# Layer 0 latent projections of a two-layer trunk: value tiles ahead of key columns, norm statistics and silus at other places, other slots for the modulation pieces

## The chip, the cores and the metric

One Trainium2 chip, 8 cores, all of them running the same program on their own part of the batch; no core waits for another. The metric is the device time of one execution in microseconds (us), which is that of the slowest core. A core has the engines PE (TensorE: matmuls), ACT (ScalarE: activations and copies), DVE (VectorE: elementwise work), POOL (GpSimd) and SP (SyncE); in this kernel POOL and SP only issue DMAs. Each engine runs its own list of instructions in order and waits for the others by semaphores.

## The reference

Two transformer layers are applied to a batch of context tokens and to two sequences of latent tokens. Layer 0, to which the change belongs, is:

```python
proj = h @ w_in                                  # 5 column blocks of 512: a|gate (2), q, k, v
z = a * sigmoid(gate)                            # conformer convolution, 31 taps, 512 channels
conv_out = silu(layer_norm(depthwise_conv(z) + conv_b, ln_g, ln_b))
q, k = axial_rope(q), axial_rope(k)              # latent tokens only
k_all, v_all = concat(k, cache_k), concat(v, cache_v)
o = rms_norm(diff_attention(q, k_all, v_all, lam), subln_g) * (1 - lam_init)
mixed = concat(conv_out, o) @ w_out
x = x + g1 * rms_norm(mixed)                     # sh1, sc1, g1, sh2, sc2, g2 = silu(cond) @ mod_w + mod_b
x = x + g2 * rms_norm(ffn(rms_norm(x) * (1 + sc2) + sh2))
```

Each core works on 1024 context tokens (two groups of 512, called group 0 and 1) and on 512 latent tokens that it owns with their surroundings (group 2), and it needs keys and values of all 1024 latent tokens of its sequence.

## The kernel before

All activations lie transposed: channels on the 128 partitions, 512 tokens along the free axis. A column of a projection is eight matmuls of 128x128 by 128x512 that add up in one bank of PSUM. There are eight banks (`ps0` to `ps7`). Each tile of PSUM or of a small scratch rotation is taken by name: `bank(key, pool)` goes round a pool of banks and waits until the earlier holder of that bank is marked free; `TD` (four tiles of 128x512 for DVE), `TA` (three for ACT), `SQ` (four) and `XB0` (two) are such rotations. `pull(generator, n)` advances a side stream by n steps, so that its instructions lie between those of the main stream. The order of the instructions of each engine is thus written out by hand, in one program for each engine (`pe_program`, `act_program`, `dve_program`, `pool_program`, `sp_program`).

Weights stream through a ring in SBUF that holds three pieces of 4096 columns (1 MB as stored). POOL issues the pieces in the order of the `plan` calls; piece i waits until the pieces whose place it takes are used up.

The stretch that the change touches, in the order of the program:

- The context attention of layer 0 (16 steps, `p0_...`) ends. SP has issued the load of the rotary tables (`rope`, four DMAs) once the last normed tile of the other latent tokens is computed (`("aT", "t", 7)`).
- The key stage: eight key columns `kS` n (column n // 2 of latent half n % 2). For each, PE computes the column, ACT copies it to bf16 (`swap_in`), PE multiplies the copy by a permutation (`swap`), and DVE makes three passes (`roped`: times cosine, times sine, sum); the first and second pass give back the banks of column and swap. Beside it runs the layer norm of the convolution of the two context groups: ACT makes the inputs of its sums (`ln_in`), PE sums them over channels (`ln_sums`), DVE makes mean, variance and the centred tiles (`ln_stats`, seven passes), ACT the root (`ln_root`), DVE the scaling (`ln_scaled`, four passes, each into a `TD` tile), ACT the silu that gives back this tile (`ln_silu`). The last two heads of the context attention are turned here too (`turned`, `p0_in`).
- The value stage: eight value tiles `vS` t, copied out by ACT alone.
- The convolution stage: for each of four channels a and gate columns, for 512 and for 30 halo tokens (`aS`, `gS`); ACT takes the sigmoid, DVE the product.
- Four query columns `qS`, roped as the keys. Then the output projections of groups 0 and 1 (`mixed_out`), whose sums of squares (`sum_part`) need ACT's copies and squares.
- The latent attention, 80 units u (`s0_scores`, `s0_out`). In a unit lie steps of the convolution taps, of the norms of groups 0 and 1 (`both`), of the twelve modulation pieces of layer 1 (`mod_piece`, every sixth unit from 4 on), and every tenth unit from 16 on a head is turned. A modulation piece and a turned head use the same bank, `ps6`: the piece gives it back by an addition on DVE, the head by `s0_in` on ACT.

Of the kernel before, what the change touches and what calls it, by code (L numbers as in the profile page):

```python
# [112 lines left out]
def build_program():  # L113
# [232 lines left out]
    for what in (3, 4, 0, 1, 2):  # L346
        plan(("in", 2, what), 4096, win_d[what])
# [22 lines left out]
    NORM_UNITS = 22  # L370


    def pe_program(e):
# [261 lines left out]
        wv = piece(("in", 2, 3), 512)  # L635
        sums = chain(ln_sums(0, ALL), ln_sums(1, ALL))
        for n in range(8):
            c, t = n // 2, n % 2
            bk = bank(("kS", n), ALL)
            h_proj(bk, ("kS", n), wv, c * 128, *latent(t), 0, 512, *([("used", ("in", 2, 3))] if n == 7 else []))  # L640
            if n:
                swap(("kS", n - 1), 512, XB0, ALL)
            if n < 2:
                turned(("O", 0, 14 + n), ALL)
            pull(sums, 2 if n else 0)
        swap(("kS", 7), 512, XB0, ALL)
        pull(sums, 2)
        wv = piece(("in", 2, 4), 512)
        for t in range(8):
            hn, h = latent(t // 4)  # L650
            bk = bank(("vS", t), ALL)
            v_proj(bk, ("vS", t), wv, 0, 512, hn, h, (t % 4) * 128, *([("used", ("in", 2, 4))] if t == 7 else []))
        for i in range(2):
# [76 lines left out]
        for u in range(80):  # L730
            if u + 2 < 80:
                s0_scores(u + 2)
            if u % 6 == 4 and u < 72:
                mod_piece(1, u // 6, (6,))
# [219 lines left out]
    def act_program(e):  # L954
# [237 lines left out]
        ins = chain(ln_in(0), ln_in(1))  # L1192
        for n in range(8):
            swap_in(("kS", n), 512, XB0)
            if n < 2:
                p0_in(14 + n)
            if n == 6:
                ln_root(0)
            pull(ins, 2)
        silus = ln_silu(0)  # L1200
        for t in range(8):
            copy_out(vS[:, t, :, 0:128], PS[("vS", t)].rearrange("p (h e) -> p h e", h=4), ("vS", t), ("vS", t, "kept"))
            if t == 2:
                ln_root(1)
            pull(silus, 1 if t >= 4 else 0)
# [5 lines left out]
        pull(ln_silu(1), 4)  # L1211
# [184 lines left out]
    def dve_program(e):  # L1396
# [274 lines left out]
        e.memset(vS[:, :, :, 128:130], 1.0).then_inc(*DVE_DONE.mark("vones2"))  # L1671
        w.wait_ge(*ready(("rope", 0)))
        for n in range(8):
            c, t = n // 2, n % 2
            roped(("kS", n), 512, rope0[t][0], rope0[t][1], kS[:, c, t * 512:(t + 1) * 512])
            if n in (3, 7):
                ln_stats(n // 7)
        ln_scaled(0)
# [12 lines left out]
        ln_scaled(1)  # L1691
# [10 lines left out]
        for u in range(80):  # L1702
# [3 lines left out]
            if u % 6 == 4 and u < 72:  # L1706
                mod_piece(1, u // 6)
                if u // 6 == 3:
# [444 lines left out]
```

## Time and profile before

| what | value |
|---|---|
| median of 3 runs | 1369.76 us (1369.38 to 1375.0) |
| the profiled execution, its own time | 1365.43 us |
| its span, slowest core (3) | 1363.7 us |
| spans of the 8 cores, 0 to 7 | 1363.4, 1354.0, 1358.1, 1363.7, 1362.4, 1358.0, 1354.7, 1361.8 us |
| mean granted TensorE clock | 0.946 to 0.956 of full |
| PE busy on core 3 | 1215.1 us, 89% of the span |
| DVE, ACT busy | 526.9 us (39%), 624.0 us (46%) |

The span runs from a core's first instruction to its last; the execution's own time is 1.7 us longer than the longest span. Busy time of PE is that of pipelined matmuls, whose ends are modelled, so the start of the next row is a better measure than the end of a row.

### The profile page before, as it was taken

The page shows a single profiled execution, that of the slowest core. Times are in us where ns is not written, and L with a number is a line of the kernel's source. Part 1 is how long each engine was busy: PE and PEld are TensorE (multiplying, and loading weights), DVE is VectorE, ACT ScalarE, POOL GpSimd, SP SyncE. Part 2 cuts the span into 40 slices and gives each one's busy share as a digit, 9 for nine tenths or more (in the row PEclk, how much of TensorE's full clock was granted, in tenths as well). Part 3 has the DMA queues.
Part 4 walks back from the last instruction along what each step waited for, and adds up shares of the span by engine and source line. Part 5 has one row for each costly group of instructions (what it writes and reads, how often), then busy time and mean ns, then how long its engine had stood idle before and what let it go on. Part 6 is the DMA issues. An engine that isn't in the chain of part 4 may idle for free.

```text
span 1363.7 us, 20877 instructions; the slowest of 8 cores (1354.0 to 1363.7 us)
## 1 busy us (share of the span) xinstructions
PE 1215.1 (89%) x7322; PEld 600.7 (44%) x7322; DVE 526.9 (39%) x1079; ACT 624.0 (46%) x1181; POOL 93.5 (7%) x178
## 2 busy tenths in 40 slices
PE   2599988889989999999899999968788899999995
PEld 1234443333445444444344454424445365555543
DVE  1232575750853343012256212355675511012248
ACT  2254675536765744211146448547496511221132
POOL 1000001000000000000101101101000010000000
PEclk9999999999979999999999999969897999999998
DMA  9839857263667363441557748535403054324313
GB/s 177 172 56 246 168 101 133 35 121 55 111 114 128 60 108 64 83 78 31 85 93 118 134 98 161 95 78 91 79 1 63 1 99 65 61 48 74 64 34 132
DMA packets 38005, 126.62 MB, mean 93 GB/s; under 512 B 7696, under 2 KB 10896, under 8 KB 31376
## 3 DMA queue, kind: packets, MB, share of 16 engines
q0 software_dynamic: 27104, 103.43, 44.7%
q1 hardware_dynamic: 10800, 21.85, 5.3%
q8 instruction: 62, 1.02, 0.3%
q14 instruction: 39, 0.32, 0.1%
HBM read 217.16 MB, written 11.53 MB: 168 GB/s over the span
## 4 chain that ended last, share of the span: by engine, by line
PE 75%; DVE 8%; DMA 6%; ACT 5%; issue 4%; SPq 0%; DVEq 0%; ACTq 0%; POOLq 0%
PE ps L397 36%; PE ps L502 15%; PE ps L465 5%; PE ps L596 4%; PE ps L403 3%; PE ps L392 2%; DVE s_tdve L1412 2%; PE ps L697 2%; DMA s_x<-xp 2%; DMA s_ring<-modw 2%; DVE s_x L1414 1%; PE ps L685 1%; PE ps L716 1%; PE ps L412 1%; PE ps L815 1%
## 5 line engine op out<-in xcount | busy, mean ns | idle before, releaser
L397 PE MATMUL ps<-s_h,s_ring 128*128 128x512 bf16 (+1 forms) x2736 | 566.9, 366 | 11.7 <-ACT s_h L979 6.6
L397 PEld LDWEIGHTS ps<-s_h,s_ring 128*128 128x128 bf16 x2736 | 266.7, 98 | 295.8 <-issue 29.3
L1569 DVE TENSOR_TENSOR s_r<-s_tact,ps 128x512 bf16<-128x512 f32 (+1 forms) x114 | 72.5, 636 | 363.8 <-PE ps L397 335.2
L502 PE MATMUL ps<-s_r,s_ring 128*128 128x512 bf16 (+1 forms) x912 | 187.2, 361 | 4.9 <-DMA s_ring<-w_down 4.3
L1099 ACT ACTIVATE s_tact<-ps 128x512 f32<-128x512 f32 (+1 forms) x132 | 73.8, 560 | 227.4 <-PE ps L397 225.8
L983 ACT ACTIVATE s_m<-ps 128x512 f32<-128x512 f32 (+2 forms) x128 | 70.4, 551 | 149.1 <-PE ps L502 74.4
L502 PEld LDWEIGHTS ps<-s_r,s_ring 128*128 128x128 bf16 x912 | 89.1, 98 | 95.2 <-issue 9.0
L392 PE MATMUL ps<-s_sqr,s_ones 128*128 128x512 bf16 (+1 forms) x200 | 72.5, 400 | 29.4 <-ACT s_sqr L961 28.4
L961 ACT ACTIVATE s_sqr<-s_m 128x512 bf16<-128x512 f32 (+1 forms) x104 | 60.5, 593 | 72.1 <-DVE s_m L1577 65.1
L465 PE MATMUL ps<-s_h,s_ring 128*128 128x512 bf16 (+1 forms) x384 | 89.0, 380 | 2.3 <-ACT s_m L983 1.1
L961 ACT ACTIVATE s_sqr<-s_x 128x512 bf16<-128x512 f32 (+1 forms) x96 | 56.3, 606 | 60.3 <-DVE s_x L1414 36.4
L1412 DVE SCALAR_TENSOR_TENSOR s_tdve<-s_m,s_mpar,s_rstd 128x512 f32<-128x512 f32 (+1 forms) x96 | 67.3, 701 | 42.2 <-ACT s_rstd L972 42.0
L1001 ACT ACTIVATE s_m<-ps 128x512 bf16<-128x512 f32 x112 | 64.2, 596 | 41.3 <-PE ps L685 26.9
L1001 ACT ACTIVATE s_r<-ps 128x512 bf16<-128x512 f32 (+1 forms) x112 | 58.6, 565 | 23.5 <-PE ps L815 22.0
L1404 DVE SCALAR_TENSOR_TENSOR s_tdve<-s_x,s_mpar,s_rstd 128x512 f32<-128x512 f32 (+1 forms) x88 | 60.2, 721 | 20.8 <-ACT s_rstd L972 13.9
L1908 POOL DMA_DIRECT2D s_ring<-w_gu x66 | 34.9, 530 | 472.1 <-PE ps L397 197.4
L1414 DVE TENSOR_TENSOR s_x<-s_x,s_tdve 128x512 f32<-128x512 f32 (+1 forms) x96 | 62.2, 648 | 10.0
L979 ACT ACTIVATE s_h<-s_tdve,s_mpar 128x512 bf16<-128x512 f32 (+1 forms) x88 | 59.6, 698 | 8.0 <-DVE s_tdve L1404 7.7
L596 PE MATMUL ps<-s_r,s_diag 128*128 128x512 bf16 x248 | 59.6, 394 | 0.0
L465 PEld LDWEIGHTS ps<-s_h,s_ring 128*128 128x128 bf16 x384 | 38.0, 102 | 45.5 <-issue 12.2
L412 PE MATMUL ps<-s_sc,s_ring 128*128 128x2 bf16 x768 | 23.0, 164 | 38.2 <-ACT s_sc L1130 15.5
L1577 DVE TENSOR_TENSOR s_m<-s_m,ps 128x512 f32<-128x512 f32 (+1 forms) x48 | 30.7, 642 | 63.3 <-PE ps L502 61.1
(125 smaller groups left out, 1069.9 us busy)
## 6 DMA issues: line engine op xcount, KB each, us to landing
s_ring<-w_gu POOLq DMA_DIRECT2D x66, 512.0 KB, 5.9
s_ring<-modw POOLq DMA_DIRECT2D x24, 1024.0 KB, 9.3
s_ring<-w_down POOLq DMA_DIRECT2D x48, 352.0 KB, 4.8
s_ring<-w_in POOLq DMA_DIRECT2D x10, 1024.0 KB, 10.7
s_ring<-w_out POOLq DMA_DIRECT2D x8, 1024.0 KB, 9.2
s_x<-xp SPq DMA_DIRECT2D x2, 2048.0 KB, 24.4
s_ring<-w_q POOLq DMA_DIRECT2D x4, 1024.0 KB, 9.2
yT<-s_x SPq DMA_DIRECT2D x16, 256.0 KB, 2.0
```

The source lines that it names most:

```text
L392: e.matmul(bk[:, 0:W], ones_t[:, :], SQ[(key, "sq", c)][:, 0:W], start=c == 0, stop=c == 7).then_inc(*PE_DONE.mark(*ev))
L397: m = e.matmul(out, wv[:, k, c0:c0 + 128], h[:, k, s0:s0 + W], start=k == 0, stop=k == 7)
L465: m = e.matmul(bk[:, 0:W], wv[:, k, (c % 4) * 128:(c % 4 + 1) * 128], hT[:, g, k, 0:W], start=k == 0, stop=k == 7)
L502: m = e.matmul(bk[:, 0:W], wv[:, j, :], hid(l, j, g, W), start=j == 0, stop=j == JH - 1)
L596: m = e.matmul(bk, dg[:, j - j0, :], zP[g][:, c, :, j:j + 256], start=j == 0, stop=j == 30)
L961: e.activation(out=buf[:, 0:W], in_=src, func=AF.Square, bias=0.0, scale=1.0).then_inc(*ACT_DONE.mark((key, "sq", c)))
L983: e.activation(out=out, in_=src, func=AF.Copy, bias=0.0, scale=1.0).then_inc(*ACT_DONE.mark(*marks, ("free", ev)))
L1001: e.activation(out=p[:, 0:W], in_=PS[key][:, 0:W], func=AF.Exp, bias=0.0, scale=0.125).then_inc(*ACT_DONE.mark(pkey, ("free", key)))
L1099: e.activation(out=t[:, 0:W], in_=PS[key][:, 0:W], func=AF.Silu, bias=0.0, scale=1.0).then_inc(*ACT_DONE.mark(key + ("silu",), ("free", key)))
L1412: e.scalar_tensor_tensor(t[:, 0:W], M[:, g, c, 0:W], par(l, 2 if kind == "m" else 5, c, g), RS[(key, "rstd")][:, 0:W], ALU.mult, ALU.mult) ...
L1414: e.tensor_tensor(xT[:, g, c, x0:x0 + W], xT[:, g, c, x0:x0 + W], t[:, 0:W], ALU.add).then_inc(*DVE_DONE.mark(("x", key, c), ("free", (key ...
L1569: e.tensor_tensor(hid(l, j, g, W), TA[ks][:, 0:W], PS[ku][:, 0:W], ALU.mult).then_inc(*DVE_DONE.mark(("hid", l, g, j), ("free", ku), ("fre ...
```

## The change

Value tiles are computed ahead of the key columns, and the two weight pieces change places in the ring. The sums of the layer norm (`ln_sums`, `ln_in`) and the last turned heads lie beside the value tiles. On DVE both `ln_stats` stand ahead of the first key, `ln_scaled(0)` behind the third key and `ln_scaled(1)` behind the last. On ACT the silus of group 0 lie between the copies of the last four keys, and those of group 1 between the copies of the four query columns. The modulation pieces of layer 1 lie in the units of `S0_MODS`.

```diff
--- before.py
+++ after.py
@@ -343,7 +343,7 @@
     for what in range(5):
         plan(("in", 0, what), 4096, win_d[what])
     plan_mod(0, 4, 12)
-    for what in (3, 4, 0, 1, 2):
+    for what in (4, 3, 0, 1, 2):
         plan(("in", 2, what), 4096, win_d[what])
     plan_out(0, 0)
     plan_mod(1, 0, 12)
@@ -368,6 +368,7 @@
     HALO = [(0, 15, 0), (15, 30, 527)]
     ALL = (0, 1, 2, 3, 4, 5, 6, 7)
     NORM_UNITS = 22
+    S0_MODS = (2, 5, 12, 22, 25, 32, 42, 45, 52, 62, 65, 72)
 
 
     def pe_program(e):
@@ -632,24 +633,25 @@
         def latent(n):
             return (("a", 0, 2), hT[:, 2]) if n == 0 else ("aT", hTT)
 
-        wv = piece(("in", 2, 3), 512)
         sums = chain(ln_sums(0, ALL), ln_sums(1, ALL))
-        for n in range(8):
-            c, t = n // 2, n % 2
-            bk = bank(("kS", n), ALL)
-            h_proj(bk, ("kS", n), wv, c * 128, *latent(t), 0, 512, *([("used", ("in", 2, 3))] if n == 7 else []))
-            if n:
-                swap(("kS", n - 1), 512, XB0, ALL)
-            if n < 2:
-                turned(("O", 0, 14 + n), ALL)
-            pull(sums, 2 if n else 0)
-        swap(("kS", 7), 512, XB0, ALL)
-        pull(sums, 2)
         wv = piece(("in", 2, 4), 512)
         for t in range(8):
             hn, h = latent(t // 4)
             bk = bank(("vS", t), ALL)
             v_proj(bk, ("vS", t), wv, 0, 512, hn, h, (t % 4) * 128, *([("used", ("in", 2, 4))] if t == 7 else []))
+            if t in (1, 2):
+                turned(("O", 0, 13 + t), ALL)
+            pull(sums, 2 if t else 0)
+        wv = piece(("in", 2, 3), 512)
+        for n in range(8):
+            c, t = n // 2, n % 2
+            bk = bank(("kS", n), ALL)
+            h_proj(bk, ("kS", n), wv, c * 128, *latent(t), 0, 512, *([("used", ("in", 2, 3))] if n == 7 else []))
+            if n == 0:
+                pull(sums, 2)
+            else:
+                swap(("kS", n - 1), 512, XB0, ALL)
+        swap(("kS", 7), 512, XB0, ALL)
         for i in range(2):
             wv = piece(("in", 2, i), 512)
             for cc in range(2):
@@ -730,8 +732,8 @@
         for u in range(80):
             if u + 2 < 80:
                 s0_scores(u + 2)
-            if u % 6 == 4 and u < 72:
-                mod_piece(1, u // 6, (6,))
+            if u in S0_MODS:
+                mod_piece(1, S0_MODS.index(u), (6,))
             r = u % 10
             pull(taps, 6 if r == 0 else 2 if r <= 5 and (u // 10) % 2 == 0 else 2 if r <= 4 else 1 if r == 5 else 0)
             pull(both, 1)
@@ -1189,26 +1191,25 @@
         head_root(("O", 0, 15))
 
 
-        ins = chain(ln_in(0), ln_in(1))
+        ins, silus = chain(ln_in(0), ln_in(1)), chain(ln_silu(0), ln_silu(1))
+        for t in range(8):
+            copy_out(vS[:, t, :, 0:128], PS[("vS", t)].rearrange("p (h e) -> p h e", h=4), ("vS", t), ("vS", t, "kept"))
+            if t in (1, 2):
+                p0_in(13 + t)
+            if t == 6:
+                ln_root(0)
+            pull(ins, 2)
         for n in range(8):
             swap_in(("kS", n), 512, XB0)
-            if n < 2:
-                p0_in(14 + n)
-            if n == 6:
-                ln_root(0)
-            pull(ins, 2)
-        silus = ln_silu(0)
-        for t in range(8):
-            copy_out(vS[:, t, :, 0:128], PS[("vS", t)].rearrange("p (h e) -> p h e", h=4), ("vS", t), ("vS", t, "kept"))
-            if t == 2:
+            if n == 2:
                 ln_root(1)
-            pull(silus, 1 if t >= 4 else 0)
+            pull(silus, 1 if n >= 4 else 0)
         for c in range(4):
             for t, W in ((0, 512), (1, 30)):
                 sigmoid(("gS", t, c), W)
         for c in range(4):
             swap_in(("qS", c), 512, XB0)
-        pull(ln_silu(1), 4)
+            pull(silus, 1)
         out_a, out_b = mixed_out(0, 0), mixed_out(0, 1)
         pull(out_a, 9)
         pull(out_b, 7)
@@ -1669,13 +1670,15 @@
 
         w.wait_ge(*ready("attended0"))
         e.memset(vS[:, :, :, 128:130], 1.0).then_inc(*DVE_DONE.mark("vones2"))
+        ln_stats(0)
+        ln_stats(1)
         w.wait_ge(*ready(("rope", 0)))
         for n in range(8):
             c, t = n // 2, n % 2
             roped(("kS", n), 512, rope0[t][0], rope0[t][1], kS[:, c, t * 512:(t + 1) * 512])
-            if n in (3, 7):
-                ln_stats(n // 7)
-        ln_scaled(0)
+            if n == 2:
+                ln_scaled(0)
+        ln_scaled(1)
         for c in range(4):
             for t in range(2):
                 ka, kg = ("aS", t, c), ("gS", t, c)
@@ -1688,7 +1691,6 @@
         diag(17)
         for c in range(4):
             roped(("qS", c), 512, rope0[0][0], rope0[0][1], qS[:, c, :])
-        ln_scaled(1)
         out_a, out_b = mixed_out(), mixed_out()
         pull(out_a, 9)
         pull(out_b, 9)
@@ -1703,9 +1705,9 @@
             n, r = divmod(u, 10)
             if r == 0 and n:
                 heads_apart(("O", 2, n - 1), [("O", 2, n - 1, 0), ("O", 2, n - 1, 1)])
-            if u % 6 == 4 and u < 72:
-                mod_piece(1, u // 6)
-                if u // 6 == 3:
+            if u in S0_MODS:
+                mod_piece(1, S0_MODS.index(u))
+                if S0_MODS.index(u) == 3:
                     mod_end(1, 0)
             pull(both, 1)
             if r == 4 and n:
```

DVE, from the memset of the ones beside the values of the latent tokens (`vones2`) on. Before, `ps` names are banks, 128x512 passes with `s_m` behind a bank are those by the rotary tables:

```order
L1671 MEMSET s_r1 128x40x2
L1510 TENSOR_TENSOR s_tdve<-ps1,s_m 128x512
L1514 TENSOR_TENSOR s_tdve<-ps4,s_m 128x512
L1516 TENSOR_TENSOR s_r1<-s_tdve 128x512
L1510 TENSOR_TENSOR s_tdve<-ps3,s_m 128x512
L1514 TENSOR_TENSOR s_tdve<-ps0,s_m 128x512
L1516 TENSOR_TENSOR s_r1<-s_tdve 128x512
```

And now:

```order
L1672 MEMSET s_r1 128x40x2
L1523 TENSOR_SCALAR s_tdve<-ps4 128x512
L1527 TENSOR_TENSOR s_tdve<-s_tdve 128x512
L1530 SCALAR_TENSOR_TENSOR s_tdve<-ps0,s_tdve 128x512
L1532 TENSOR_TENSOR s_m<-s_m,s_tdve 128x512 x4
L1523 TENSOR_SCALAR s_tdve<-ps3 128x512
L1527 TENSOR_TENSOR s_tdve<-s_tdve 128x512
L1530 SCALAR_TENSOR_TENSOR s_tdve<-ps6,s_tdve 128x512
L1532 TENSOR_TENSOR s_m<-s_m,s_tdve 128x512 x4
L1511 TENSOR_TENSOR s_tdve<-ps7,s_m 128x512
L1515 TENSOR_TENSOR s_tdve<-ps1,s_m 128x512
L1517 TENSOR_TENSOR s_r1<-s_tdve 128x512
```

The fourteen passes of the two `ln_stats` stand ahead of the first key; before, seven stood behind the fourth key and seven behind the eighth.

ACT, from the copy of the first query column on, before (L995 is the copy of `swap_in`, L1045 the silu of the layer norm, L983 and L961 copy and square of the output projection):

```order
L995 ACTIVATE s_m<-ps7 128x512
L995 ACTIVATE s_m<-ps0 128x512
L995 ACTIVATE s_m<-ps2 128x512
L995 ACTIVATE s_m<-ps4 128x512
L1045 ACTIVATE s_h<-s_tdve,s_lnbt,s_lngt 128x512 x4
L983 ACTIVATE s_m<-ps0 128x512
L983 ACTIVATE s_m<-ps1 128x512
L961 ACTIVATE s_sqr<-s_m 128x512
```

And now, with all names two lines further down the file:

```order
L997 ACTIVATE s_m<-ps7 128x512
L1047 ACTIVATE s_h<-s_tdve,s_lnbt,s_lngt 128x512
L997 ACTIVATE s_m<-ps0 128x512
L1047 ACTIVATE s_h<-s_tdve,s_lnbt,s_lngt 128x512
L997 ACTIVATE s_m<-ps2 128x512
L1047 ACTIVATE s_h<-s_tdve,s_lnbt,s_lngt 128x512
L997 ACTIVATE s_m<-ps4 128x512
L1047 ACTIVATE s_h<-s_tdve,s_lnbt,s_lngt 128x512
L985 ACTIVATE s_m<-ps0 128x512
L985 ACTIVATE s_m<-ps1 128x512
L963 ACTIVATE s_sqr<-s_m 128x512
```

The four silus of group 1 stood between the last copy of a query and the first copy of the output projection; now one stands behind each copy of a query.

PE in the latent attention, around the turned head of unit 26 (L429; L412 is a modulation piece, L392 a sum of squares of the norms, L685 and L716 the scores and outputs of the attention), before:

```order
L429 MATMUL ps6<-s_identb,s_ob 128x128 x2
L685 MATMUL ps2<-s_r1 128x256 x2
L392 MATMUL ps7<-s_sqr,s_ones 128x512
L716 MATMUL ps4<-s_r1,s_m 128x129 x2
L716 MATMUL ps5<-s_r1,s_m 128x129 x2
L685 MATMUL ps0<-s_r1 128x256 x2
L412 MATMUL ps6<-s_sc,s_ring 128x2 x32
```

And now, from the scores issued in unit 25 on:

```order
L687 MATMUL ps0<-s_r1 128x256 x2
L413 MATMUL ps6<-s_sc,s_ring 128x2 x32
L699 MATMUL ps3<-s_r1,s_diag 128x512 x2
L393 MATMUL ps7<-s_sqr,s_ones 128x512
L718 MATMUL ps4<-s_r1,s_m 128x129 x2
L718 MATMUL ps5<-s_r1,s_m 128x129 x2
L687 MATMUL ps1<-s_r1 128x256 x2
L393 MATMUL ps7<-s_sqr,s_ones 128x512
L718 MATMUL ps4<-s_r1,s_m 128x129 x2
L718 MATMUL ps5<-s_r1,s_m 128x129 x2
L430 MATMUL ps6<-s_identb,s_ob 128x128 x2
```

The fifth modulation piece stood in unit 28, two units behind the turned head in bank `ps6`; now it stands in unit 25, one unit ahead of it.

## Rows read from the trace of the kernel before

**Rows 1.** The profile page, core 3: shares of the chain that ended last.

```profile
PE 75%; DVE 8%; DMA 6%; ACT 5%; issue 4%; SPq 0%; DVEq 0%; ACTq 0%; POOLq 0%
```

**Rows 2.** Span and granted clock of two of the cores.

```profile
core 0: 1363.4 us, clock 0.950
...
core 3: 1363.7 us, clock 0.954
```

**Rows 3.** PE's waits on core 3, 224 to 345 us: total, times, longest.

```profile
PE ps L392 <- ACT s_sqr L961: 7.9, 3, 4.8
PE ps L397 <- DVE s_tdve L1510: 5.0, 1, 5.0
```

**Rows 4.** Timeline of DVE, core 3: start, length, row, idle before and releaser.

```profile
236.05 0.69 DVE L1510 TENSOR_TENSOR s_tdve<-ps,s_m 128x512 f32<-128x512 f32 x1 [8.31 <-DMA s_m<-rope]
```

**Rows 5.** Timeline of PE, core 3, the key column behind that wait.

```profile
236.89 3.57 PE L397 MATMUL ps<-s_m,s_ring 128*128 128x512 bf16 x8 [4.99 <-DVE s_tdve L1510]
```

**Rows 6.** Timeline of PE, core 0, key stage to output projection.

```profile
227.22 1.89 PE L397 MATMUL ps<-s_h,s_ring 128*128 128x512 bf16 x8
228.95 0.28 PE L429 MATMUL ps<-s_identb,s_ob 128*128 128x128 bf16 x2
...
241.41 1.89 PE L397 MATMUL ps<-s_m,s_ring 128*128 128x512 bf16 x8 [1.91 <-DVE s_tdve L1522]
...
254.05 5.34 PE L403 MATMUL ps<-s_ring,s_h 128*128 128x512 bf16 x24 [1.65 <-DVE s_tdve L1522]
...
281.56 3.61 PE L397 MATMUL ps<-s_h,s_ring 128*128 128x512 bf16 x16
...
300.28 0.58 PE L392 MATMUL ps<-s_sqr,s_ones 128*128 128x512 bf16 x1 [4.82 <-ACT s_sqr L961]
...
306.88 0.38 PE L392 MATMUL ps<-s_sqr,s_ones 128*128 128x512 bf16 x1
```

**Rows 7.** Timeline of DVE, core 0, in the key stage.

```profile
242.23 0.69 DVE L1529 SCALAR_TENSOR_TENSOR s_tdve<-ps,s_tdve 128x512 f32<-128x512 f32 x1 [0.17 <-DVE s_tdve L1526]
...
245.24 0.69 DVE L1510 TENSOR_TENSOR s_tdve<-ps,s_m 128x512 f32<-128x512 f32 x1
...
247.24 0.68 DVE L1510 TENSOR_TENSOR s_tdve<-ps,s_m 128x512 f32<-128x512 f32 x1
...
257.89 2.49 DVE L1539 TENSOR_TENSOR s_tdve<-s_m,s_rstd 128x512 f32<-128x512 f32 x4
```

**Rows 8.** Timeline of ACT, core 0: a table load and the silu behind it.

```profile
261.83 1.28 ACT L1045 ACT_TABLE_LOAD   x1
263.13 0.81 ACT L1045 ACTIVATE s_h<-s_tdve,s_lnbt,s_lngt 128x512 bf16<-128x512 f32 x1
```

**Rows 9.** Timeline of PE, core 0, units 26 to 31 of the latent attention.

```profile
375.38 0.28 PE L429 MATMUL ps<-s_identb,s_ob 128*128 128x128 bf16 x2
...
380.44 0.99 PE L412 MATMUL ps<-s_sc,s_ring 128*128 128x2 bf16 x32 [3.56 <-ACT s_h L1019]
...
387.81 0.39 PE L685 MATMUL ps<-s_r 64*128 64x256 bf16 x2
```

**Rows 10.** Timeline of DVE, core 0, there.

```profile
376.20 0.75 DVE L1412 SCALAR_TENSOR_TENSOR s_tdve<-s_m,s_mpar,s_rstd 128x512 f32<-128x512 f32 x1
...
377.66 0.75 DVE L1412 SCALAR_TENSOR_TENSOR s_tdve<-s_m,s_mpar,s_rstd 128x512 f32<-128x512 f32 x1
```

**Rows 11.** Timeline of ACT, core 0, there.

```profile
379.30 0.63 ACT L961 ACTIVATE s_sqr<-s_x 128x512 bf16<-128x512 f32 x1 [0.34 <-DVE s_x L1414]
379.83 0.46 ACT L1019 ACTIVATE s_h<-ps,s_lamw 128x256 bf16<-128x256 f32 x1
```

**Rows 12.** PE's waits on core 0, 336 to 450 us.

```profile
PE ps L412 <- ACT s_h L1019: 4.4, 2, 3.6
...
PE ps L429 <- DVE s_mpar L1419: 1.1, 2, 0.9
```

**Rows 13.** DMA issues on core 0, 200 to 340 us: count, size, median us to landing.

```profile
s_ring<-w_in POOLq DMA_DIRECT2D x5, 1024.0 KB, 9.7
```

## The prediction

> **What bounds the kernel now.** First the profile page: three quarters of the chain that ended last are PE's own work [rows 1], so the end comes earlier by what PE waits less, if nothing behind it waits in its place. Then the spans of the cores: core 3 ends last, but core 0 only 0.3 us earlier [rows 2], and the two are slow for different reasons. On core 3 DVE waits 8.31 us for the rotary tables [rows 4], PE 4.99 us for a bank that DVE has yet to give back [rows 3], and the column behind that wait takes 3.57 us in place of 1.89 [rows 5]: the clock has fallen to its lower level, 1.2 GHz. Core 0 gets there later, finds its tables landed and has no such wait: its first waits in the timeline of PE are others [rows 6]. So what the change takes from the table wait does not shorten core 0, and core 0 would then be the last. I therefore work the sum out on core 0.
>
> There the timeline of PE shows, from the key stage on, waits of 1.91 and 1.65 us for banks that the layer norm holds, and one of 4.82 us for ACT's first square of the output projection [rows 6]. In the latent attention it shows 3.56 us at a modulation piece [rows 9]; the list of waits adds a second one at such a piece (4.4 in all, so 0.8) and two at a turned head (1.1 in all, the longer 0.9) [rows 12]. All of them lie where the change moves something.
>
> **The change part by part.** A column of eight matmuls takes 1.73 us from start to start (227.22 to 228.95), one matmul of 512 thus 0.22 [rows 6].
>
> *Values first, then keys.* Value tiles need only ACT, so no wait for tables or DVE stands there. Eight of them (13.8 us), seven pairs of sums (3.0), two turned heads and half a microsecond of small waits carry PE from 227.2 to 245.1. The first key ends at 246.9, the last two sums at 247.3. Only then can DVE form the second variance. Variance and four centring passes took 3.0 us (242.23 to 245.24), a roped key 2.0 (245.24 to 247.24), four scaling passes 2.4 (the row's 2.49 less the overlap) [rows 7]. So DVE starts roping at 250.4, has three keys at 256.4 and the first scaling at 258.8. Now the scaled tiles hold all four tiles of TD, and key 3 can be roped only as silus give them back. The first silu waits for its tile (257.0), a table load of 1.3 and itself 0.8 [rows 8], to 259.1; the other three lie between copies of keys, the last ends near 263.0. That costs DVE about 1.6 us. Five more keys (10.0), 1.6, and the second scaling (2.4) bring it to 272.8, and its first product for the convolution gives a bank back at 273.5. PE has all but that bank: it would be there at 271.2, with waits of about 0.9, 0.7 and 0.8 us on the way (a copy behind a silu, two banks). It waits 2.3 us, and then has two of four channels left. A channel takes 3.85 us: from 254.05 seven value tiles lead to 266.2, and four channels to 281.56 [rows 6]. So the queries start at 281.2 in place of 281.56: a gain of 0.4 us. PE waited 3.6 us here before, and waits 4.6 now; against that stands that no norm waits between. What is late next is DVE: it is the bound of this stage. Bounds: if no silu is waited for, 2.0 us are gained; if each of the four costs a further round of 1 us, 3.6 are lost. I take 0.4. On cores like core 3 the wait for tables goes too: 5.0 us and some 2.2 of lower clock, so these cores gain 7 us more and drop out as the last ones.
>
> *Weights.* The second a/gate piece is issued when the values are done (245.1) and lands 9.7 us later [rows 13], near 255; it is needed at 273. The query piece is issued after the last key (262) and needed at 281. Cover: 18 and 9 us. The second modulation piece is free to load four output columns, their sums and five units ahead of its use, some 13 us against 9.7.
>
> *Silus between query copies.* The wait of 4.82 us ends with ACT's square, behind four silus that wait for DVE's last scaling. Now that scaling is done before the convolution, and a silu (0.8) lies behind each query copy (0.5) in a column of 1.73. The load of 1.3 us is met once and made up by the third query. PE then meets the copies as they come. DVE's second pass of query 1 waits for the fourth silu's tile, about 9 us behind the first query, yet the third output column needs its bank 11 us behind it and PE comes at 11.8. The lower clock behind the wait goes as well: from 300.28 to 306.88 lie two columns and two sums, 3.9 us at the full clock [rows 6], so 2.7 were lost. Gain: 4.8 + 2.7 = 7.5; bounds 4.8 (the clock falls elsewhere) and 7.5.
>
> *Modulation slots.* The piece of unit 28 waited for the turned head's bank, which ACT gives back at 379.83 + 0.4 [rows 11]. In unit 25 the bank is free. What comes instead: the head of unit 26 waits for DVE's addition, which stands behind a diagonal tile until 376.2 [rows 10], so PE turns it at 376.4 and not at 375.38 [rows 9]. Then PE is bound by the squares of the norm, which DVE feeds at 1.46 us a tile (376.20 to 377.66) [rows 10]: the square at 379.30 ends at 380.0 with the addition's 0.1 ahead of it [rows 11]. From there sum, output, scores, six taps, sum and output (2.7 us) lead to 382.7, the start of unit 31, before 387.81 [rows 9]: 5.1 us gained, 3.0 of which are the lower clock (380.44 to 387.81 for 4.4 us of work). Units 16, 46 and 58 had waits of 0.9, 0.2 and 0.8 at this bank [rows 12], and now hold no such pair. Pieces at units 2 and 5 fill waits for squares, less 0.5 us that DVE waits for the earlier piece: 0.3. Together 7.3; bounds 3.5 (only the waits at the pieces of units 16, 46, 58 and half of the 3.56) and 9 (lower clock behind other pieces gone too).
>
> **Sum**, core 0: 0.4 + 7.5 + 7.3 = 15.2 us. Its span goes from 1363.4 to 1348.2, and the others end earlier (core 3: 1363.7 less some 22). The profiled execution took 1365.43 us, 1.7 more than its span and 4.3 less than the median of the runs shown. I set the 15.2 against that median: 1369.76 - 15.2 = 1354.5 us.
>
> **The rivals.** (B) In the timed runs the last core is one that waits for its tables. For it: core 3 was last in this execution; against it: core 0 is as late. It would gain some 21 us: 1348.5. (C) The stage of the keys gets worse: copies, silus, permutations and roping wait on each other in turn, as two of XB0, four of TD and eight banks are all in use. It costs 4 to 5 us more: 1359.5. (D) The slots bring little, since DVE's norm chain sets units 20 to 30 anyway: 1360.5. (E) The 15 us are given back in the rest of the kernel, where DMA or clock set the pace, or the waits only move: 1369.8. Against it: nothing there waits for a time of day, every weight is issued on PE's own progress.
>
> (F) Slower. PE's four new waits (0.9 to 2.3 us) lie close together between 258 and 273. Should the clock fall to 1.2 GHz there and stay until the queries are done, 28 us of PE's work take 28 us longer: 1354.5 + 28 = 1382. It decides from about 15 us of work at the lower level on. Against it: behind waits of 1.91 and 1.65 us the clock held (8 matmuls in 1.89, 24 in 5.34) [rows 6], and behind 4.82 it was back after two columns. The Trainium skill ("TensorE: Matmul & The Clock Gate", A second HAM failure mode: psum-queue depth-cycling) speaks for it: 512-wide matmuls that cycle through PSUM banks idle briefly between groups, and the clock swings between its levels. By that page the stage would cost PE more than its waits; by the rows it does not, and I keep to the rows.
>
> (G) A table load holds ACT longer than its row. With 1.4 us more at each of the two loads that now stand ahead of a waiting PE, roping of key 3 and the second permutation come later, together 2.3 us: 1356.8. The rows speak against it: the silu starts 1.30 us behind the start of the load [rows 8]. The Trainium skill ("ScalarE: Activation LUTs", What ACT_TABLE_LOAD costs) states about 1.28 us of load and 1.38 of drain for each switch; no drain is seen here.
>
> **How the numbers follow.** My forecast has a chance of 0.54, with 1350 to 1359 as its own range; B 0.12, C 0.13, D 0.08, E 0.06, F 0.05, G 0.02. Left out of 1347 to 1363 are E and F and the ends of B, C and D, some 0.2. A measurement of this kernel tells changes from about 0.5%, 6.8 us. Faster by more: all but E and F, less 0.03 for the far ends of C and D: 0.86. Within it: 0.09. Slower: 0.05.
>
> **What would show it.** In the profile after: no wait of DVE for the tables; PE without a wait through the values; PE waiting near the third channel for DVE's product (2.3 us), the queries starting at 281.2 on core 0; the wait for ACT's first square of the output projection gone, and its columns at 1.73; no wait at a modulation piece, one of about 0.9 at the head of unit 26. I am wrong if DVE ropes later than 250.4, if half-clock columns stand between 258 and 290, or if the last core gains much less than core 0 does.

## The result and the profile after

| | before | after |
|---|---|---|
| median | 1369.57 us (1366.19 to 1375.0, 4 runs) | 1354.09 us (1350.89 to 1354.58, 4 runs) |
| ratio | | 0.9877, 95% interval 0.9853 to 0.9901 |
| spans of the cores, 0 to 7 | in the table ahead | 1347.2, 1345.2, 1341.1, 1347.7, 1347.9, 1342.2, 1349.4, 1342.8 us |

The change took 15.5 us; the forecast was 15.2 us, 1354.5. The total hides three terms that were not what I said, so the stages are read one by one. In part of the executions a pair of cores (0 and 1, 2 and 3, ...) or a whole die is late or at a lower clock, whatever the kernel, and below "undisturbed" names the executions and the cores of which this is not so.

Line numbers after are 1 higher than before on PE and DVE, and 2 higher on ACT and in PE's scores, taps and outputs of the latent attention.

Timeline of PE after, core 0, from the first value tiles to the output projection (start, length, row, idle before and releaser), as [rows 6] of before:

```profile
225.94 3.62 PE L404 MATMUL ps<-s_ring,s_h 128*128 128x512 bf16 x16
...
243.79 0.90 PE L440 MATMUL ps<-s_sqr,s_ones 128*128 128x512 bf16 x2 [0.44 <-ACT s_sqr L1038]
244.52 1.89 PE L398 MATMUL ps<-s_h,s_ring 128*128 128x512 bf16 x8
...
259.45 0.38 PE L421 MATMUL ps<-s_m,s_permb 128*128 128x512 bf16 x1 [1.17 <-ACT s_m L997]
...
262.52 0.38 PE L421 MATMUL ps<-s_m,s_permb 128*128 128x512 bf16 x1 [0.66 <-ACT s_m L997]
...
265.45 1.89 PE L398 MATMUL ps<-s_h,s_ring 128*128 128x512 bf16 x8 [0.82 <-DVE s_tdve L1511]
...
273.85 3.61 PE L398 MATMUL ps<-s_h,s_ring 128*128 128x512 bf16 x16 [2.13 <-DVE s_r L1445]
...
281.55 3.61 PE L398 MATMUL ps<-s_h,s_ring 128*128 128x512 bf16 x16
...
295.30 0.38 PE L393 MATMUL ps<-s_sqr,s_ones 128*128 128x512 bf16 x1
```

Core 0 came to this stage 1.28 us earlier than before (225.94 against 227.22), so lengths count, not times of day. From the first column to the queries it now takes 55.61 us, before 54.34: 1.3 us more. The sum at 295.30, which waited 4.82 us before, waits for nothing.

Timeline of DVE after, core 0, which sets that stage, as [rows 7]:

```profile
246.95 0.69 DVE L1530 SCALAR_TENSOR_TENSOR s_tdve<-ps,s_tdve 128x512 f32<-128x512 f32 x1 [3.73 <-PE ps L440]
...
249.96 0.68 DVE L1511 TENSOR_TENSOR s_tdve<-ps,s_m 128x512 f32<-128x512 f32 x1
...
255.95 2.49 DVE L1540 TENSOR_TENSOR s_tdve<-s_m,s_rstd 128x512 f32<-128x512 f32 x4
258.92 0.69 DVE L1511 TENSOR_TENSOR s_tdve<-ps,s_m 128x512 f32<-128x512 f32 x1 [0.48 <-ACT s_h L1047]
260.18 0.69 DVE L1515 TENSOR_TENSOR s_tdve<-ps,s_m 128x512 f32<-128x512 f32 x1 [0.56 <-ACT s_h L1047]
...
263.21 0.69 DVE L1515 TENSOR_TENSOR s_tdve<-ps,s_m 128x512 f32<-128x512 f32 x1 [0.94 <-ACT s_h L1047]
...
270.61 2.49 DVE L1540 TENSOR_TENSOR s_tdve<-s_m,s_rstd 128x512 f32<-128x512 f32 x4
273.01 0.84 DVE L1445 TENSOR_TENSOR s_r<-ps,s_tact 128x512 bf16<-128x512 f32 x3
```

These rows show the chain end to end: roping starts at 249.96 without any wait for tables ([rows 4] is gone on all cores), three keys, the scaling of group 0, three waits for ACT's silus (1.98 us), five keys, the scaling of group 1, and only at 273.01 the product for which PE waits 2.13 us.

PE's waits after on core 0, 336 to 450 us, as [rows 12], and the longest of the new kind in the timeline of PE:

```profile
PE ps L718 <- DVE s_m L1476: 3.1, 3, 1.8
PE ps L718 <- ACT s_m L1003: 2.9, 5, 1.0
PE ps L393 <- ACT s_sqr L963: 2.2, 4, 0.8
```

```profile
376.09 0.53 PE L718 MATMUL ps<-s_r,s_m 128*128 128x129 bf16 x4 [1.83 <-DVE s_m L1476]
...
378.31 1.01 PE L413 MATMUL ps<-s_sc,s_ring 128*128 128x2 bf16 x32
379.19 1.01 PE L699 MATMUL ps<-s_r,s_diag 128*128 128x512 bf16 x2
```

Both waits of [rows 12] are gone. In their place, besides longer waits for ACT's copies (L1003, 2.9 us in all; before 1.6, at L1001), stands a wait of the first output of a head for `heads_apart` (L1476, DVE parts the two halves of the head before and gives back banks `ps4` and `ps5`), 0.37, 0.93 and 1.83 us at units 10, 20 and 30. DVE is busy without a gap ahead of the longest of these waits, and has a diagonal tile to build first:

```profile
373.68 1.08 DVE L1457 TENSOR_TENSOR s_diag<-s_identb,s_convwt 128x896 bf16<-128x896 bf16 x1
374.68 0.23 DVE L1468 RECIPROCAL s_den<-ps 128x2 f32<-128x2 f32 x2
374.95 0.73 DVE L1472 TENSOR_SCALAR s_m<-ps,s_den,s_lamw 128x128 f32<-128x128 f32 x2
375.60 0.60 DVE L1476 SCALAR_TENSOR_TENSOR s_m<-ps,s_den,s_m 128x128 f32<-128x128 f32 x2
```

So PE waits little less than before: from the first output of unit 0 to that of unit 79 on core 0 its waits add up to 9.3 us before and 8.2 after. What changed more is the clock. In the same stretch PE's busy time fell from 101.75 to 96.89 us and the granted clock rose from 0.88 to 0.94, for the same matmuls. Of the 6.2 us by which this stage became shorter, 4.9 are faster work.

### The profile page after: what moved, and what is told of

Its sections match the earlier page's. It is cut to its first block, busy times and chain, and to the rows that moved or that the text cites. A ratio compares the mean times of both kernels' runs of the same rounds, so it can differ in the third digit from the quotient of the medians.

```text
span 1349.4 us, 20873 instructions; the slowest of 8 cores (1341.1 to 1349.4 us)
## 1 busy us (share of the span) xinstructions
PE 1207.8 (90%) x7322; PEld 598.3 (44%) x7322; DVE 527.6 (39%) x1079; ACT 623.5 (46%) x1181; POOL 93.5 (7%) x178
## 3 DMA queue, kind: packets, MB, share of 16 engines
q0 software_dynamic: 27104, 103.43, 47.5%
## 4 chain that ended last, share of the span: by engine, by line
PE 76%; DVE 8%; DMA 6%; ACT 5%; issue 5%; DVEq 0%; ACTq 0%; SPq 0%; POOLq 0%
PE ps L398 37%; PE ps L503 15%; PE ps L466 5%; PE ps L597 4%; PE ps L404 3%; PE ps L393 2%; DVE s_tdve L1413 2%; DMA s_x<-xp 2%; PE ps L699 2%; DMA s_ring<-modw 2%; PE ps L687 1%; DVE s_x L1415 1%; PE ps L718 1%; PE ps L413 1%; PE ps L817 1%
## 5 line engine op out<-in xcount | busy, mean ns | idle before, releaser
L1003 ACT ACTIVATE s_m<-ps 128x512 bf16<-128x512 f32 x112 | 64.2, 598 | 37.9 <-PE ps L687 25.3
L1003 ACT ACTIVATE s_r<-ps 128x512 bf16<-128x512 f32 (+1 forms) x112 | 58.5, 565 | 23.2 <-PE ps L817 21.8
```

The source lines that it names most:

```text
L1003: e.activation(out=p[:, 0:W], in_=PS[key][:, 0:W], func=AF.Exp, bias=0.0, scale=0.125).then_inc(*ACT_DONE.mark(pkey, ("free", key)))
```

## The experiments

Twelve kernels, of which one is the kernel after again, were run in three rounds. The last column has the undisturbed times and how many of the executions they are; the stages are read on undisturbed cores, where most lengths come back within 0.2 us. The first four kernels named below (`keys_first`, `silus_undone`, `slots_undone`, `slots_alone`) had no run of after beside them and have at most two undisturbed times each, so their times only support what their stages show. "Keys" is from the first column or value tile (about 226 us) to the queries, "projections" from there to the first output of unit 0, "units" from there to that of unit 79.

| kernel | keys, tables landed (waited for) | projections | units | undisturbed times (us) |
|---|---|---|---|---|
| before | 54.3 (56.8 to 61.6) | 52.7 to 53.4; 55.2 on two cores | 109.0 to 109.2; 111.3 on two | 1366.19 to 1369.76 (3 of 4) |
| after | 55.6; 57.2 on four cores | 46.0 to 46.9 | 104.1 to 105.2 | 1350.89 to 1354.58 (4 of 4) |
| `keys_first` | 54.3 (55.5 to 61.6) | 46.0 to 47.5 | 104.3 to 104.7 | 1359.2 (1 of 5) |
| `silus_undone` | 53.3 | 52.4 to 55.3 | 104.1 to 104.6; 110 on two | 1361.2, 1361.5 (2 of 4) |
| `silus_alone` | 54.3 (58.9 to 61.5) | 46.0 to 47.5 | 109.2 to 110; 114.4 to 114.9 on four | 1366.25 (1 of 13) |
| `slots_undone` | 55.6; 57.2 | 46.7 to 46.9 | 110; 116.2 on two | 1358.5 (1 of 4) |
| `slots_alone` | 54.3 (62.0 to 63.1) | 53.0 to 53.7 | 104.1 to 105.3 | none of 4 |
| `after_again` | 55.4 on one, 57.1 to 57.3 | 46.8 to 46.9 | 105.0 to 105.1 | 1356.07 median (4 of 6) |
| `scaled_later` | 53.3 | 46.0 to 47.0 | 104.5 to 106.4 | 1352.92 median (5 of 8) |
| `diag_later` | 55.6; 57.3 on one | 46.0 to 46.9 | 105.7 to 106.0; 104.6, 100.8 on one each | 1353.26 median (3 of 6) |
| `all_three` | 52.4 | 46.0 to 47.4 | 104.7 to 105.6; 100.9 on one | 1348.56 median (4 of 12) |
| `two_of_three` | 52.4 | 46.0 to 47.0 | 104.0 to 105.0 | 1347.31, 1352.29 (2 of 6) |
| `sums_later` | 55.6; 57.2 | 43.6 | 105.0 to 105.1; 108.2 on two | 1353.61, 1353.83 (2 of 6) |
| `best` | 52.4 | 43.6 | 105.4 to 107.0 | none of 12 |

**Which step brings what.** `keys_first` is after with the order of the key stage undone, on all three engines:

```diff
-    for what in (4, 3, 0, 1, 2):
+    for what in (3, 4, 0, 1, 2):
...
         for n in range(8):
             swap_in(("kS", n), 512, XB0)
+            if n < 2:
+                p0_in(14 + n)
+            if n == 6:
+                ln_root(0)
+            pull(ins, 2)
```

> The kernel after with the order of the key stage undone: keys first, then values, sums, statistics and silus of group 0 at their places of before; the other two steps stay. Theory read from the trace after (the key stage is 1.3 us longer on a core that finds its rotary tables landed, and 7 us shorter on one that waits for them): on core 0 from the first column to the queries 54.3 us and not 55.6, with the waits of 1.9 and 1.65 us back; on the cores that wait for tables the wait of 3 to 5 us back; in the time about 3 to 5 us slower than after, 1357 to 1359, as one of several such cores comes last. Rival, the step as recorded in the prediction (core 0 gains 0.4 and is the last): 1354.5, core 0 0.4 us longer. Rival 2, the tables no longer wait since the cores start alike: no table wait and a faster kernel, 1352.8.

The lengths came as the trace had it. List of PE's waits, core 5, 224 to 290 us, with the wait for the tables (L1511) as before:

```profile
PE ps L398 <- DVE s_tdve L1511: 5.4, 1, 5.4
PE ps L398 <- DVE s_tdve L1523: 1.9, 1, 1.9
PE ps L404 <- DVE s_tdve L1523: 1.6, 1, 1.6
```

Four of the cores stand at 59.6 to 61.6, and the one time of 1359.2 lies at the upper end of the 1357 to 1359 expected. So the new order does not help every core, it spares those that meet the tables too early.

```diff
         for c in range(4):
             swap_in(("qS", c), 512, XB0)
-            pull(silus, 1)
+        pull(silus, 4)
```

(and on DVE `ln_scaled(1)` behind the query roping.)

> The kernel after with its silu step undone: the scaling of group 1 behind the query roping and its four silus behind the four query copies. Theory: PE's wait of about 4.8 us for ACT's first square is back on every core, with the lower clock behind it; from the queries to the first unit of the latent attention 55.2 us again and not 46.8; but the product for the convolution no longer stands behind a scaling, so PE's wait of 2.1 us ahead of the third channel goes. Net on core 0: 8.4 - 2.1 = 6.3 us slower than after, 1360.4. Rival: the clock falls anyway, only the wait comes back: 1356.8. Rival 2: the wait at the third channel moves on to the query stage: 1362.5.

The wait is back with its lower clock, but the keys take 53.3 us: 2.3 less than after and 1.0 less than before. The value order by itself is thus a gain of 1.0, and the silu step costs 2.3 in the key stage. The wait at the third channel is gone, as expected, and the time is 1 us above the 1360.4 expected. Timeline of PE, core 1:

```profile
299.15 0.59 PE L393 MATMUL ps<-s_sqr,s_ones 128*128 128x512 bf16 x1 [4.82 <-ACT s_sqr L963]
299.53 3.62 PE L466 MATMUL ps<-s_h,s_ring 128*128 128x512 bf16 x8
```

`slots_undone` is after with `S0_MODS = tuple(range(4, 72, 6))`; `slots_alone` is before with the slots of after.

> The kernel after with the modulation pieces of layer 1 back in the units 6i + 4. Theory: the latent attention takes 111.5 us from the first to the last unit on core 0 in place of 105.1, the wait at the piece of unit 28 for the turned head's bank is back (3 to 4 us), and the three waits for the banks of the head's output (3.1 us in all) are smaller: 6.2 us slower than after, 1360.3. Rival, term as predicted: 7.3 us, 1361.4. Rival 2: the units' place came from the earlier phase of DVE in this kernel, not from the slots: under 3 us, 1357 or less.

> The kernel before with the new slots of the modulation pieces alone. Theory (the three steps add up): attention 105 us on core 0 in place of 111.5; the rest unchanged: 1369.6 - 6.2 = 1363.4. Rival (the steps only pay together, since the attention meets DVE in another phase when it begins 8 us later): less than 3 us, 1367 or more.

The slots alone take the units from 109 to 104 or 105, 4 to 5 us, and with the other steps 5 us, on two cores 11. Core 0 took 104.2 in `slots_alone` (105 expected) and 110.0 in `slots_undone` (111.5 expected); both rivals with less than 3 us are out by the stage. No time of `slots_alone` was undisturbed, so the step is read from the stage only. What the slots trade is again more clock than waiting: on core 0 the waits of the units add up to 9.3 us in `slots_undone` and 8.2 in after, the granted clock is 0.90 against 0.94.

```diff
         for c in range(4):
             swap_in(("qS", c), 512, XB0)
-        pull(ln_silu(1), 4)
+            pull(silus, 1)
```

(`silus_alone`, on before; on DVE `ln_scaled(1)` stands behind `ln_scaled(0)`.)

> The kernel before with the silu step alone: scaling of group 1 on DVE behind that of group 0, ahead of the products of the convolution, and its four silus on ACT between the copies of the query columns. Theory: PE's wait of 4.8 us for ACT's first square goes; 46.8 us from the queries to the first unit in place of 52.7 to 55.2, and since the convolution begins later than the scaling, no new wait at its third channel (first column to queries 54.3 us as in before, on a core that finds its tables): 6 to 8 us faster than before, ratio 0.995. Rival: the scaling delays the convolution here as it does in after, by 2.1 us: ratio 0.9965. Rival 2: the gain only comes together with values ahead of keys, under 2 us: ratio 0.999.

The projections are 46 to 47.5 us as expected and no wait appears at the third channel, but on four of the six undisturbed cores the units take 114.4 to 114.9 us, so no time was gained that can be told: the ratio to before is 1.0039 (0.9946 to 1.0132), against 0.995 expected. On core 1 the three stages are 216.5 us, before 216.1: there all is given back. (Cores 0 and 2 of before took 220.8 and 220.6, and cores 0 and 6 of `silus_alone` kept their units at 109.2 and 110, so this does not hold of every core.) The waits do not explain it. PE's waits in the units of core 1 are those of before, one for one (the total for L412 4.7 us against 4.4, the others equal), but PE is busy for 105.18 us against 99.62, at a granted clock of 0.85 against 0.91. Windows of 10 us at the same distance from unit 0, before and then `silus_alone`, core 1 (columns: window and length; busy time and number of instructions of PE, PEld, DVE, ACT and POOL; the granted clock, 1.00 being 2.4 GHz; the DMA share and GB/s):

```profile
358.10:368.10 10.00, 10.00 (x87) 4.95 (x87) 7.76 (x18) 7.84 (x18) 0.53 (x1) 0.85 0.64 122
...
378.10:388.10 10.00, 10.00 (x87) 4.78 (x85) 3.96 (x12) 5.71 (x16) 0.53 (x1) 0.82 0.49 97
```

```profile
353.70:363.70 10.00, 10.00 (x77) 4.60 (x77) 6.38 (x16) 6.71 (x13) 0.53 (x1) 0.67 0.56 102
...
373.70:383.70 10.00, 10.00 (x51) 4.24 (x50) 3.83 (x9) 3.92 (x7) 0.53 (x1) 0.65 0.59 107
```

PE is busy all 10 us in each, and gets through fewer matmuls. With the new slots the units take 104 to 105 us with either placing of the silus, but for two cores of `silus_undone` (110). So beside the slots the silu step pays, but by less than its term: the three stages together have a median over the cores of 211.1 us in `silus_undone` and 208.3 in after, 2.8 us less, as the key stage gives 2.3 to 3.9 back.

**What is left to gain.** Three edits on after:

```diff
-        ln_scaled(1)
...
+            if c == 1:
+                ln_scaled(1)
```

> The kernel after once more, to stand beside the three kernels below on one chip. Expected: 1354.1, 15.3 us under the kernel before; from its first column to the queries 55.6 us on a core without the lower clock behind PE's wait at the third channel, 57.3 with it; queries to the first unit 46.0 to 46.9; first to last unit 104.1 to 105.1.

> The kernel after with the scaling of group 1 on DVE moved from behind the last key to behind the products of the second channel. Theory: PE's wait of 2.1 us ahead of the third channel is this scaling (2.4 us on DVE); it goes, with the lower clock that follows it on some cores, and nothing waits for the scaling before the first silu behind the first query copy: 53.4 us from the first column to the queries on every core in place of 55.6 to 57.3, the rest unchanged, so 2.2 us faster than after, 1351.9, and up to 3.9. Rival: DVE's roping of the keys is what is late, so the wait shrinks only by part, under 1 us: 1353.5. Rival 2: the silus of group 1 come later and PE waits at the output projection: no gain, 1354.1.

The first column to the queries: 53.3 us on every core (0.2 less on two), against 55.4 and 57.2 for `after_again`. PE goes without a wait into the third channel (timeline of PE, core 1):

```profile
273.60 3.61 PE L398 MATMUL ps<-s_h,s_ring 128*128 128x512 bf16 x16
277.05 0.55 PE L398 MATMUL ps<-s_m,s_ring 128*128 128x30 bf16 x16
```

In the medians of the undisturbed times it is 3.2 us, but the two ranges overlap (1350.53 to 1356.26 against 1354.83 to 1358.34), and the ratios to before (0.9915, 0.9861 to 0.9969, against 0.992, 0.9897 to 0.9942) do not tell them apart. The gain is shown for the stage, not for the time. The wait of 2.1 us was the scaling of group 1, not the roping.

```diff
                 heads_apart(("O", 2, n - 1), [("O", 2, n - 1, 0), ("O", 2, n - 1, 1)])
+                diag(17 + 2 * n)
...
-            if r in (4, 8) and n < 7:
-                diag(18 + 2 * n + r // 8)
+            if r == 4 and n < 7:
+                diag(18 + 2 * n)
```

> The kernel after with every second diagonal tile of the latent attention built by DVE behind the parting of a head's output (head's first unit) and no longer two units ahead of it. Theory: PE's three waits for this parting (0.4, 0.9 and 1.8 us, 3.1 in all on core 0) stand behind 1.1 us of the diagonal tile, so the first two go, the third falls to 0.7, and the lower clock behind it (some 2.5 us) goes too; the tile is ready 1.1 us behind the parting, PE's taps come 1.9 us behind it: 104.1 to 105.1 us from the first to the last unit become 100.5, 1350 in all. Rival: the norm passes of DVE (1.46 us a unit) are the bound there, the wait moves to a square or to the taps, and under 1 us is gained: 1353.5. Rival 2, slower: PE waits for the tile at the third unit of every head, 0.5 us or more each time: 1358.

The waits for L1476 are gone on core 1, yet its units take 106.0 us, 1 more than with them. All waits of its units add up to 6.2 us, in after to 8.2. Core 3, which still waits 0.82 for L1476 and 7.7 in all, takes 100.8. Again the clock differs: windows of core 3, then of core 1.

```profile
353.90:363.90 10.00, 9.62 (x122) 5.58 (x122) 9.05 (x20) 8.94 (x22) 0.70 (x2) 1.00 0.42 72
363.90:373.90 10.00, 7.00 (x51) 3.09 (x49) 9.54 (x19) 6.63 (x14) 0.35 (x1) 1.00 0.86 156
373.90:383.90 10.00, 8.81 (x98) 4.85 (x96) 6.69 (x13) 8.94 (x21) 0.53 (x1) 0.98 0.60 107
```

```profile
354.40:364.40 10.00, 9.03 (x71) 4.20 (x70) 6.56 (x16) 7.21 (x15) 0.53 (x1) 0.66 0.13 26
364.40:374.40 10.00, 8.36 (x83) 4.32 (x82) 9.38 (x16) 7.10 (x18) 0.53 (x1) 0.90 0.93 152
374.40:384.40 10.00, 10.00 (x83) 4.86 (x81) 5.41 (x13) 6.17 (x16) 0.53 (x1) 0.76 0.39 72
```

The third edit moves `ln_root(0)` from the seventh value copy to behind the first key's copy, so that it no longer stands ahead of the last squares. `all_three` has all of them, `two_of_three` all but the diagonal tile:

> Both of these edits, and the root of group 0 on ACT moved from between value copies to behind the first key's copy. Theory: the square that ACT gives 0.44 us late ahead of the first key comes in time and DVE's roping starts 0.4 us earlier: 53.0 us from the first column to the queries, 46 to 47 to the first unit, 100.5 through the units; 1354.1 - 2.6 - 4 = 1347.5. Rival: the terms meet (the attention begins earlier and DVE is behind): 1350.

> The kernel after with the scaling of group 1 behind the second channel's products and the root of group 0 behind the first key's copy; diagonal tiles as in after. Theory: the diagonal tile's place is worth nothing by itself, since the lower clock takes the place of the waits: 52.4 us from the first column to the queries, 46 to 47, then 104 to 105 through the units, so the same as all_three, 3.2 us under after. Rival: the diagonal tile's place was worth 1 to 2 us: attention 106 or more without it and 2 us slower than all_three.

The key stage is 52.4 us in both, 0.9 less than in `scaled_later` and so 0.5 more than I gave the root. The units of `all_three` did not fall to the expected 100.5 but on one core. Its undisturbed times (1346.87 to 1352.24) lie below all of `after_again` (1354.83 to 1358.34) on the same chip in the same round, by 7.5 us at the medians. That rests on 4 of 12 and 4 of 6 executions: the ratios to before, 0.9914 (0.9856 to 0.9972) and 0.992 (0.9897 to 0.9942), do not tell the two apart, and the three stages are 3 to 6 us shorter on most cores, so the 7.5 is not settled. `two_of_three` has only two times to set beside it; its stages are as short, so what the diagonal tile's place is worth was not resolved.

```diff
-        pull(out_a, 9)
-        pull(out_b, 7)
+        pull(out_a, 8)
+        pull(out_b, 1)
+        pull(out_a, 1)
+        pull(out_b, 6)
...
-        pull(out_b, 2)
+        pull(out_b, 1)
+        pull(taps, 6)
+        pull(out_b, 1)
```

(`sums_later`, PE alone; the first unit then pulls no taps.)

> The kernel after with PE's last two sums of group 0 of the output projection behind the first column of group 1, and the last two of group 1 behind the first six taps of the latent attention. Theory: PE's wait of 1.14 us goes, that of 1.95 us is covered but for the copy of the last column, whose bank the taps take (1.4 us of it stay), and the six taps run at the full clock (1.3 us in place of 2.3): 44.0 us from the queries to the first unit in place of 46.8. Attention unchanged at 105: 2.8 us faster than after. Rival: the lower clock only comes at a later wait, so the attention is as much longer: no gain. Rival 2: the attention runs at the full clock to unit 30 and is shorter too, 100.8: 7 us.

> That edit together with the three of all_three (scaling of group 1 behind the second channel's products, root of group 0 behind the first key's copy, every second diagonal tile behind the parting). Theory: 52.4 us from the first column to the queries, 44 to the first unit, and 100.8 us (clock full, as on one core of diag_later) to 105.8 (lower clock, as on its others) through the units: 2.8 us faster than all_three, 1345.8. Rival: the clock of the attention takes it back, 1348.6.

The projections fall to 43.6 us on every core, 3.2 less than 46.8. On two cores of `sums_later` the units take 108.2 in place of 105 and give it back; in `best` they take 105.4 to 107.0. So the rival of each (the clock takes it back) holds on part of the cores: in `sums_later` core 3 took 108.2 at a granted clock of 0.91, core 2 took 105.05 at 0.97. The ratio of `sums_later` to before, 0.9896 (0.9694 to 1.0098), shows no gain in time. No undisturbed time of `best` exists, so whether it beats `all_three` stays open.

## Why the prediction was right in its sum, and where not

- **The last core.** I said that core 0 would be the last, since the table wait was no part of its time. Core 0 gained 16.2 us (1363.4 to 1347.2, 15.2 forecast), but core 6 is the last at 1349.4. After the units core 0 needs 913.7 us and core 6 917.1, which needed only 911.8 before. In the four executions of after the last core is 6, 6, 2 and 2, and core 2 alone runs from 1341.1 to 1353.0. So which core is last is partly a draw behind this stretch; what makes it so was not tried. Rival B (a core that waited for tables gains 21 us and is last) did not happen, and neither did the 22 us that I gave core 3: its span fell by 16.0 (1363.7 to 1347.7). It lost its table wait, but its key stage only went from 61.6 to 57.3, 4.3 us, where the 0.4 and the 7 make 7.4: the 1.3 us that the new order costs and 1.7 of lower clock at the third channel stood against it.
- **Keys: this term failed.** +0.4 forecast, -1.3 measured. The mechanism and the bound (DVE) were right, its size not: roping starts 24.0 us behind the first column (23.2 forecast; 0.44 of the difference is the wait at 243.79 behind the root on ACT, which I had costed at nothing), the silus cost 1.98 in place of 1.6, and the product comes 47.1 us behind the first column, where 45.6 was said. PE's four waits (1.17, 0.66, 0.82, 2.13) stand where I had them (0.9, 0.7, 0.8, 2.3). `silus_undone` and `scaled_later` also show that 2.3 us of this belong to the silu step and could be had back.
- **Weights.** No wait for a piece of `w_in` or of a modulation: right.
- **Silus between query copies.** 7.5 forecast. Core 0 gained 8.4 (55.2 to 46.8) and core 2 9.2, but the six other cores 5.8 to 7.4. The sum took this term as free of the others, and it is not: it costs 2.3 us in the key stage, and alone it was worth nothing on core 1.
- **Slots: near in size, wrong in make-up.** 7.3 forecast, 6.2 measured on core 0 (111.3 to 105.1; 7.2 on core 2, 3.9 to 5.1 on the six others). I had 4.3 us as waits and work in their place, and 3.0 as lower clock; measured, the waits fell by 1.1 and PE's busy time by 4.9. The wait at the piece of unit 28 went, but unit 31 starts only 2.9 us earlier within the stage (51.06 us behind the first output of unit 0 before, 48.17 after), where 5.1 were forecast for this piece alone; the other 3.3 us come behind it, where I had 1.0 (units 46 and 58). The wait of 0.9 at the head of unit 26 is not in after; it shows in `diag_later` (0.93). That PE, once free, would meet DVE at `heads_apart` I had not seen: 3.1 us and the lower clock behind the last of them.
- **Errors of opposite sign.** Keys 1.7 too high, silus 0.9 too low, slots 1.1 too high; the earlier start (1.3) and a shorter rest of the kernel (1.7), which I had not counted, filled it up on core 0. That the sum came within 0.3 us of the 15.5 measured is thus luck, all the more as another core was last.
- **Rivals.** C (keys stage worse by 4 to 5) happened by 1.7. D (the slots bring little) did not happen: the units took at least 3.9 us less on every core. E (the gain is given back behind) happened in part on core 6: the rest of the kernel took 5.2 us more there and 1.7 more on core 1, and 1.5 to 4.8 less on the six others. F (clock down until the queries are done): behind the wait of 2.1 us the clock fell on cores 1, 3, 4 and 7 for one channel, not on the other four. Timeline of PE, core 3:

```profile
272.73 5.28 PE L398 MATMUL ps<-s_h,s_ring 128*128 128x512 bf16 x16 [2.12 <-DVE s_r L1445]
...
278.25 3.61 PE L398 MATMUL ps<-s_h,s_ring 128*128 128x512 bf16 x16
```

It cost 1.7 us, not 28, and was back at 2.4 GHz by the next channel. The Trainium skill ("TensorE: Matmul & The Clock Gate", A second HAM failure mode: psum-queue depth-cycling) says that the clock swings between its levels when 512-wide matmuls cycle through PSUM banks with short gaps. The trace agrees here on four cores for one channel (16 matmuls in 5.18 to 5.28 us), and not on the other four (3.61). G (a table load drains ACT): the silu follows 1.30 us behind the start of the load here too (timeline of ACT, core 0), so the drain of 1.38 us in the Trainium skill ("ScalarE: Activation LUTs", What ACT_TABLE_LOAD costs) is again not seen.

```profile
256.71 1.28 ACT L1047 ACT_TABLE_LOAD   x1 [1.62 <-DVE s_tdve L1540]
258.01 0.81 ACT L1047 ACTIVATE s_h<-s_tdve,s_lnbt,s_lngt 128x512 bf16<-128x512 f32 x1
```

## What to carry to other kernels

Terms that are worked out apart on one core need not add up: one step here took 6 to 9 us off its own stage, gave some of it back in another, and without a second step left nothing on some cores. When a wait of PE goes, list what stands ahead of the next instruction that gives a bank back on the other engine (here 1.08 us of a diagonal tile and 2.49 us of a scaling), since that is where PE arrives next. And read the granted clock of the stage beside its waits: a list of waits that gets shorter is no gain if the same work is then done at the lower level.

## What was not expected of the hardware

The same program with nearly the same waits was granted different clocks on different cores: units of 100.8 us (granted clock 1.00, 1.00 and 0.98 of full speed in three windows) against 106.0 us (0.66, 0.90 and 0.76) in one execution of `diag_later`. The core with less waiting in the units (6.2 us against 7.7) had the lower clock. What decides it was not separated here. Secondly, the length of one wait does not tell whether the clock falls: behind 2.13 us it held on core 0, behind 2.12 us it fell on core 3.
